# Closing a block of the expert sums on VectorE behind the next block's first dots

## What was changed

The close of a block becomes a function, `finish(b)`. For the first two of the three blocks it no longer stands at the block's end, but in the next block, after the dots of its first head and before that head's weights; that first head is written out ahead of the loop. The last block is closed where it was. The wait on `u_used`, which guards the buffer `unread[0]` that the dots write too, counts one head further.

```diff
--- before.py
+++ after.py
@@ -1824,6 +1824,22 @@
                     V.tensor_tensor(x2_0[:, cols], x2_0[:, cols], unread[0][:, cols], ALU.add).then_inc(y0_ready, 1)
                 dve.wait_ge(y0_ready, 2)
 
+            def finish(b):
+
+                y = x2[:, b, :].rearrange("p (a b) -> p a b", a=2)
+                m = unread[0].rearrange("p (a b) -> p a b", a=2)
+                if b + 1 < NG:
+                    dve.wait_ge(summed, b + 1)
+                    dve.wait_ge(u_used, PK * (PH * (b + 1) + 1))
+                else:
+                    dve.wait_ge(v_used, PK * NG * PH - SHARED)
+                for h in range(2):
+                    V.tensor_tensor(m[:, h, :], mods[:, 5, 512 * h:512 * h + 512], sums[:, h, :], ALU.mult)\
+                     .then_inc(sums_read, 1)
+                    dve.wait_ge(sums_read, 2 * b + h + 1)
+                    V.tensor_tensor(y[:, h, :], y[:, h, :], m[:, h, :], ALU.add).then_inc(y_ready, 1)
+                dve.wait_ge(y_ready, 2 * (b + 1))
+
             for b in range(NG):
 
                 turn = PH * (b + 1) - AHEAD
@@ -1835,7 +1851,13 @@
                     for i in range(2):
                         weights(i)
                         route(0, i + AHEAD)
-                with dve.Fori(max(2, PH * b), turn) as i:
+                if b:
+                    i = PH * b
+                    dots(b, i, i * 32 - 16)
+                    finish(b - 1)
+                    weights(i)
+                    route(b, i + AHEAD)
+                with dve.Fori(PH * b + 1 if b else 2, turn) as i:
                     dots(b, i, i * 32 - 16)
                     weights(i)
                     route(b, i + AHEAD)
@@ -1861,19 +1883,8 @@
                     step(V.tensor_tensor(part, part, mods[:, 5, :], ALU.mult))
                     step(V.tensor_tensor(x2[:, b, :], x2[:, b, :], part, ALU.add))
 
-                if b + 1 < NG:
-                    dve.wait_ge(summed, b + 1)
-                else:
-                    dve.wait_ge(v_used, PK * NG * PH - SHARED)
-                y = x2[:, b, :].rearrange("p (a b) -> p a b", a=2)
-                m = unread[0].rearrange("p (a b) -> p a b", a=2)
-                dve.wait_ge(u_used, PK * PH * (b + 1))
-                for h in range(2):
-                    V.tensor_tensor(m[:, h, :], mods[:, 5, 512 * h:512 * h + 512], sums[:, h, :], ALU.mult)\
-                     .then_inc(sums_read, 1)
-                    dve.wait_ge(sums_read, 2 * b + h + 1)
-                    V.tensor_tensor(y[:, h, :], y[:, h, :], m[:, h, :], ALU.add).then_inc(y_ready, 1)
-                dve.wait_ge(y_ready, 2 * (b + 1))
+                if b == NG - 1:
+                    finish(b)
 
 
 _INS = ["x", "c", "w_ada", "b_ada", "norm1_g", "norm2_g", "w_in", "hg_lb", "hg_onorm_g", "q_norm_g", "k_norm_g",
```

## What the kernel has to compute

```python
def peer_ffn(h, wq, subkeys, u, vtab):
    ...
    top_s, pos = lax.top_k(cand, PEER_TOPK)                    # 16 per head
    eidx = jnp.take_along_axis(cidx, pos, axis=-1)
    gates = jax.nn.softmax(top_s, axis=-1).astype(h.dtype)
    def block(args):                                           # 128 tokens
        xb, eb, gb = args
        a = jax.nn.gelu(jnp.einsum('td,thkd->thk', xb, u[eb]), approximate=False)
        return jnp.einsum('thk,thkd->td', gb * a, vtab[eb])
...
x = x + g2[:, None] * peer_ffn(h2, peer_wq[l], peer_subkeys[l], peer_u[l], peer_v[l])
```

## The kernel as it stood

| | |
|---|---|
| time, median of 3 (lowest to highest) | 1999.47 us (1997.49 to 2003.21) |
| profiled execution: time, span | 2009.95 us, 2008.2 us |
| busy share PE, DVE, ACT, POOL | 75%, 64%, 20%, 55% |
| DMA share and rate, 1087 to 1131 us, 1219 to 1263 us, 1571 to 1615 us | 1.00 each; 386, 387, 391 GB/s |
| the same at the first close, 1263 to 1307, 1307 to 1351, 1351 to 1395 us | 1.02, 0.90, 0.97; 401, 319, 366 GB/s |
| the same at the second close, 1615 to 1659, 1659 to 1703, 1703 to 1747 us | 1.03, 0.92, 0.98; 410, 335, 363 GB/s |
| granted TensorE clock, 1219 to 1263 us | 0.85 |

### Its profile

The page is one execution under the profiler, slowest core; times in us unless marked ns, Lnnn a source line. Parts: engine busy times, 40 slices in busy tenths (PEclk is TensorE's granted clock), DMA queues, the critical chain, the costliest instruction groups (busy, mean ns, idle before and its releaser), DMA issues.

```text
span 2008.2 us, 19334 instructions
## 1 busy us (share of the span) xinstructions
PE 1496.8 (75%) x4720; PEld 755.4 (38%) x4720; DVE 1284.4 (64%) x2964; ACT 397.2 (20%) x891; POOL 1100.2 (55%) x1074
## 2 busy tenths in 40 slices
PE   5999799964757589889687777655677775667776
PEld 2544646632333256545233332222233332223332
DVE  5645411787869848544856667586676658677645
ACT  2123421112112220211221111111221111122110
POOL 0000000634544536555767777787777777777775
PEclk9999899986869689889788888878888887888888
DMA  9851244867767759897999999999999999999997
GB/s 360 303 188 45 108 162 167 334 224 271 276 238 281 258 236 395 330 333 295 399 332 386 390 382 383 396 319 373 374 385 396 387 410 337 376 386 384 393 390 304
DMA packets 172576, 636.97 MB, mean 317 GB/s; under 512 B 21089, under 2 KB 21217, under 8 KB 167905
## 3 DMA queue, kind: packets, MB, share of 16 engines
q0 software_dynamic: 147456, 536.94, 70.4%
q1 hardware_dynamic: 25058, 99.29, 13.0%
HBM read 634.06 MB, written 2.10 MB: 317 GB/s over the span
## 4 chain that ended last, share of the span: by engine, by line
PE 52%; DVE 14%; issue 12%; DMA 11%; POOL 7%; ACT 2%; SPq 1%; POOLq 0%; DVEq 0%; ACTq 0%
PE PS L1315 26%; PE PS L1022 20%; DMA WR<-in_peer_u,idx_now 7%; POOL WR L661 5%; DVE MODS L1804 2%; PE PS L1143 2%; DMA WR<-in_peer_v,idx_now 2%; DVE XR L1804 2%; DMA WR<-in_peer_u,AI 1%; PE PS L1028 1%; POOL WR L631 1%; DVE VG L1713 1%; POOL WR L617 1%; DVE selw L1712 1%; DMA XR<-in_x 1%
## 5 line engine op out<-in xcount | busy, mean ns | idle before, releaser
L1315 PE MATMUL PS<-WR,SM 128*128 128x512 f32 x1520 | 710.0, 631 | 298.4 <-ACT SM L994 298.4
L1315 PEld LDWEIGHTS PS<-WR,SM 128*128 128x128 f32 x1520 | 306.8, 204 | 702.7 <-issue 389.2
L661 POOL DMA_INDIRECT WR<-in_peer_u,idx_now x384 | 408.2, 1063 | 149.1 <-issue 93.1
L661 POOL DMA_INDIRECT WR<-in_peer_v,idx_now x384 | 393.4, 1024 | 126.3 <-issue 109.3
L1804 DVE CUSTOM_DVE_ANT_0 MODS<-WR,HT 128x1024 f32<-128x1024 f32 x192 | 235.6, 1227 | 171.4 <-DMA WR<-in_peer_u,idx_now 165.3
L617 POOL DMA_INDIRECT WR<-in_peer_u,AI x128 | 145.1, 1134 | 204.1 <-DVE onorm L1592 121.2
L1804 DVE CUSTOM_DVE_ANT_0 XR<-WR,HT 128x1024 f32<-128x1024 f32 x192 | 235.3, 1225 | 26.2 <-DMA WR<-in_peer_u,idx_now 22.4
L631 POOL DMA_INDIRECT WR<-in_peer_v,idx_now x128 | 136.8, 1069 | 181.2 <-PE PS L1143 143.9
L1022 PE MATMUL PS<-HT,WR 128*128 128x384 f32 (+1 forms) x448 | 162.1, 520 | 0.6 <-DMA WR<-in_w_packed 0.6
L987 ACT ACTIVATE aw<-aw 128x16 f32<-128x16 f32 x24 | 5.2, 216 | 722.8 <-DVE aw L1804 722.8
L1022 PE MATMUL PS<-WR,HT 128*128 128x512 f32 (+1 forms) x320 | 127.3, 557 | 0.0
(11 more groups left out here) (302 smaller groups left out, 1650.6 us busy)
## 6 DMA issues: line engine op xcount, KB each, us to landing
WR<-in_w_packed SPq DMA_DIRECT2D x30, 1024.0 KB, 7.8
WR<-in_w_in SPq DMA_DIRECT2D x4, 4096.0 KB, 14.2
XR<-in_w_ada SPq DMA_DIRECT2D x16, 1024.0 KB, 5.2
WR<-in_w_ada SPq DMA_DIRECT2D x4, 2048.0 KB, 13.5
WR<-in_peer_v,idx_now POOLq DMA_INDIRECT x512, 6.5
WR<-in_peer_u,idx_now POOLq DMA_INDIRECT x384, 6.0
WR<-in_w_out SPq DMA_DIRECT2D x1, 4096.0 KB, 13.0
WR<-in_w_in SPq DMA_DIRECT2D x1, 3072.0 KB, 13.6
```

The costliest lines, as they stand in the source:

```text
L661: pool.indirect_dma_start(row(slot), None, src[0], bass.IndirectOffsetOnAxis(ap=now[:, k:k + 1], axis=0)).then_inc(arrived[slot], 16)
L1315: last = nc.tensor.matmul(sums[:, h, :], diag[:, k, :], row(k)[:, 512 * h:512 * h + 512], start=False, stop=ends and k == ks - 1)
```

## Timing with the edit

Faster: a run takes 0.96% less time than it did.

The changed kernel took 1980.91 us (median of 4, 1976.97 to 1984.17) against 1999.36 us (median of 4, 1997.49 to 2003.21): 18.45 us less, ratio 0.9904, 95% interval 0.9881 to 0.9928. Two later series on other chips gave 0.9933 (0.9910 to 0.9956; 1983.48 against 1998.94 us) and 0.9905 (0.9873 to 0.9937; 1982.06 against 2000.87 us). By the medians the gain is 15 to 19 us, by the ratios 13 to 19 us.

What follows compares the result with a forecast made beforehand. The prediction took the DMA engines, fully loaded by gathers at about 385 GB/s, as the bound. Closes worth 12 to 17.5 us, less some 2 to 6, gave about 11 us gained: 1988.5 us, range 1983 to 1994.

Steps and rivals of the forecast that it cites:

- The main cause: At a block's end VectorE sits 16.48 us until TensorE has summed the block; the change starts dots when their rows land.
- The ceiling: Cost of the first two closes, three heads across each against 43.4 us per head: 10.3 + 7.2 = 17.5 us.
- The deductions: Losses the change keeps or adds at the two closes, from late passes and output stores: some 2 to 6 us.
- the first pass of the next block: Behind each moved close TensorE's pass starts about 3.7 us late, mostly hidden by rows in flight: 0.5 to 2.5 us per close.
- output stores: At the moved closes the stores now fall into full DMA queues: about 1 us each.
- 12 us counted from missing bytes: Around the two closes, weak DMA stretches with the stronger ones beside them lack nearer 12 us of fetching.
- the bound: In the last three blocks the gathers load the DMA engines fully, at about 385 GB/s; a head takes 43.4 us.
- The other side: Full queues make early dots useless; close delays weights and clearing 3.7 us at two blocks: about 2007 us; slower given 0.03.

## Review

### Why the prediction was wrong on the size

**The main cause, rightly read.** Before the change VectorE stood 16.48 us at the first close until TensorE had summed the block, and rows of the next head that landed in that time lay there unused. Its first dot started 20.2 us behind the head's first gather, with the change 5.3 us behind it. Starting the dots when their rows land is the whole gain: with the close put ahead of the dots again, and all else of the change kept, the kernel took 2001.06 us, the 2001.47 us of the kernel before. Across the two closes three heads went from 140.5 to 129.4 us and from 137.4 to 127.8 us.

**The ceiling, near, and in part by luck.** The prediction priced the two closes at 17.5 us, by what three heads across each take beyond 43.4 us a head. Measured gains were 18.5, 15.5 and 18.8 us in three series. But the 17.5 us came from one execution that took 2009.95 us, against a median of 1999.36 us; with the close put back ahead of the dots, an execution of 1997.61 us shows 11.7 us for the two closes. And the gain holds a part that the prediction did not have: with the change three heads across a close take 127.1 to 129.6 us in three traces, less than the 130.2 us of three ordinary ones, some 2 to 4 us for both closes. Why they take less stays open.

**The deductions, wrong.** This is the step that failed. The prediction took off 0.5 to 2.5 us per close for the first pass of the next block, which starts late behind the close and the clearing, and about 1 us per close for output stores that fall into full DMA queues, and it leaned on 12 us counted from missing bytes (13 us by its own table at 385 GB/s). This made 11 us of 17.5 us. Its two deductions add up to 3 to 7 us, where its sum took 2 to 6. The pass does start late, and about as late as the 3.7 us that it forecast: 47.2 to 48.2 us behind the one before it, 3.8 to 4.8 us more than a head. But with the close moved ahead of the last four dots, so that the pass starts 3.1 us earlier, the kernel took 1982.70 us against 1982.06 us on the same chip, and the third pass came no earlier (130.2 and 129.5 us behind the last pass of the closed block, against 127.1 and 129.2 us). The times alone would leave room for a few us; the passes show none. The 1 us per store was worked out from no row, and no run tried the stores alone; three heads across a close, shorter than three ordinary ones, give no sign of a cost.

**The step behind it: the bound.** The prediction called the DMA engines the bound, as their share read 1.00 at 385 GB/s. Gathers of half the bytes left them at 0.63 and 182 GB/s, and a head took 46 us instead of 43.4. Two GpSimd memsets of 0.95 us more per head, which move no byte, cost 4.7 us per head, 103 us in all. What bounds is GpSimd, which issues 32 gathers per head at 1.02 us in the mean and 0.30 us of issue each and waits for nobody in ordinary heads. This is also why the late pass is free. After the first close GpSimd gathers 16 rows of `v` until 1320.5 us, and only then rows of `u`, into slots that the pass begun at 1311.2 us has been freeing since. How far behind that of GpSimd the DMA engines' own limit lies no run shows, as none made GpSimd's work in an ordinary head shorter; across the closes of the changed kernel they moved 399 GB/s, so there is at least a little room. The page "SBUF — State Buffer" of the Trainium skill, section "A bandwidth-pool intuition that's wrong (but worth ruling out)", says that "HBM is almost always your end-to-end bottleneck, not SBUF". The run with half the bytes shows that it isn't the bottleneck here.

**Where the cost of a close sat.** GpSimd first waited for a dot, 2.65 and 4.2 us, and then issued beside 16 gapless dots at up to 1.99 us a gather. Its busy time across the closes fell by 9.5 and 4.0 us with the change, its idle time by 1.7 and 5.6 us. The stretched gathers alone are not the cause: with the close ahead of the dots again and a gap forced between those dots the gathers took 1.07 us, and the kernel took 2008.19 us, 7.1 us more than without the gap, as the longer row of dots made TensorE's pass late and GpSimd waited 8.6 us for its slots. Late dots lengthen both chains, and only early ones shorten both.

**The other side.** The rival was that early dots free nothing because the queues are full, and that the close then delays every weight and costs 3.7 us per block (2007 us). Its first point failed: across the closes the DMA engines went from 361 and 371 to 399 and 398 GB/s. Of its second the delay is there, 2.8 us between the last dot and the weights, but not the cost.

### What to carry to other kernels

A DMA share of 1.00 doesn't make the DMA engines the bound. Look at the engine that issues the transfers too; if its only idle time is its own issue time, it is the first suspect, and a few us of extra work on it alone put that to the test. Where an engine has work that has arrived, put a wait for another engine's end behind that work, and price the gain by whole periods across the stall, in more than one trace: here two traces gave 17.5 and 11.7 us for the same stalls. Deduct a delay only after looking whether the next thing that depends on it is already busy with something else.

### What the runs showed of the hardware

- An indirect gather of 128 rows of 4096 bytes took GpSimd 0.94 us and 0.30 us of issue with VectorE idle or at short operations, 1.07 us beside dots of 128x1024 with a forced gap between them (one every 1.38 us), and up to 1.99 us beside dots that follow each other every 1.15 us. The gap alone doesn't set it: with rows of half the bytes a dot started every 1.53 us, and the gathers beside dots took 1.27 us in the mean. The page "SBUF — State Buffer" of the Trainium skill, section "SBUF: two separate sides", describes a possible reason: VectorE and GpSimd share a pair of ports under an exclusive lock, and a VectorE operation with two SBUF inputs holds it against a GpSimd operation that reads SBUF. The dots read two SBUF tensors and the gather reads its indices from SBUF, and the stretch from 0.94 to 1.99 us agrees with it. No run here tried the lock apart from other causes.
- Faster transfers didn't help, and the kernel got slower with them (one run). With 2048-byte rows a gather landed after 3.7 us instead of 6.3 us, the dots began earlier beside GpSimd's gathers of `u`, the median of these grew from 0.96 to 1.19 us, and the head from 43.4 to 46 us.
- A microsecond on GpSimd cost about two in this kernel: 2.3 us more ahead of the gathers made a head 4.7 us longer, the other 2.4 us being longer gathers of `u` beside dots.
